# Mask of the compressed units as a TensorE product, their weights applied behind the values, and one z gate job moved

**Profiler page.** How to read it: one execution, slowest core, us unless ns; L and a number is a source line. 1 busy time by engine, 2 the same in 40 slices (tenths; PEclk the granted TensorE clock), 3 DMA queues, 4 the chain that set the end, 5 groups by cost and what they waited for, 6 DMA issues and landing times.

```text
span 703.5 us, 13573 instructions
## 1 busy us (share of the span) xinstructions
PE 662.7 (94%) x5517; PEld 468.0 (67%) x5517; DVE 376.7 (54%) x701; ACT 239.7 (34%) x649; POOL 151.6 (22%) x297
## 2 busy tenths in 40 slices
PE   2999999999999999998998999979899999999996
PEld 1898797999767786655655555556676666664442
DVE  2887876688523511324666676664555544324443
ACT  1021143223200001013675766724333333773211
POOL 7721222100004440000054543421112111000000
PEclk9999999999999999999899999999999999999998
DMA  9999996540014223003540013551766868511121
GB/s 224 313 386 349 377 398 237 188 170 1 1 28 128 61 90 99 1 1 104 235 185 2 1 46 137 181 198 51 269 208 224 289 221 282 187 51 54 60 95 55
DMA packets 39874, 108.79 MB, mean 155 GB/s; under 512 B 6556, under 2 KB 19915, under 8 KB 39717
## 3 DMA queue, kind: packets, MB, share of 16 engines
q1 hardware_dynamic: 29352, 56.87, 23.4%
q0 software_dynamic: 9280, 50.34, 20.5%
q10 hardware_dynamic: 1181, 0.72, 0.4%
HBM read 102.58 MB, written 11.59 MB: 162 GB/s over the span
## 4 chain that ended last, share of the span: by engine, by line
PE 88%; DVE 6%; ACT 3%; issue 1%; DMA 1%; POOL 0%; POOLq 0%; ACTq 0%; DVEq 0%
PE ps L1000 19%; PE ps L1193 9%; PE ps L1493 8%; PE ps L1158 8%; PE ps L1330 5%; PE ps L1219 4%; PE ps L1267 4%; PE ps L1243 4%; PE ps L1411 3%; PE ps L1395 3%; PE ps L1343 2%; DVE top L2253 2%; PE ps L1356 2%; PE ps L948 2%; PE ps L1222 1%
## 5 line engine op out<-in xcount | busy, mean ns | idle before, releaser
L1000 PE MATMUL ps<-xd,w 128*128 128x192 f32 (+1 forms) x512 | 94.9, 329 | 0.1
L1000 PEld LDWEIGHTS ps<-xd,w 128*128 128x128 f32 x512 | 85.5, 192 | 1.7 <-DVE xd L1902 1.5
L1894 DVE STREAM_TRANSPOSE xt<-cache 128x768 f32<-128x768 f32 x64 | 62.2, 973 | 27.7 <-PE ps L1000 26.1
L1193 PE MATMUL ps<-wcols,hT 128*128 128x384 f32 (+1 forms) x192 | 65.4, 497 | 0.0
L1330 PE MATMUL ps<-zw,hT 128*128 128x256 f32 x256 | 63.5, 388 | 1.6 <-ACT z_gate L1748 0.9
L1902 DVE TENSOR_TENSOR xd<-xt 128x768 f32<-128x768 f32 x64 | 58.7, 917 | 2.7 <-PE ps L1000 2.7
L2153 DVE TENSOR_REDUCE peak<-ps 128x2 f32<-128x1024 f32 (+3 forms) x48 | 39.4, 822 | 33.9 <-PE ps L1222 33.8
L1493 PE MATMUL ps<-w_o,mixT 128*128 128x512 f32 x128 | 55.8, 594 | 0.0
L1000 PE MATMUL ps<-xt,w_both 128*128 128x192 f32 x256 | 54.9, 338 | 0.5 <-DVE xt L1894 0.5
L1711 ACT ACTIVATE probs<-ps,peak 128x512 f32<-128x512 f32 (+3 forms) x96 | 49.8, 525 | 16.1 <-DVE peak L2153 15.2
L1193 PEld LDWEIGHTS ps<-wcols,hT 128*128 128x128 f32 x192 | 36.0, 190 | 25.5 <-issue 9.5
(11 more groups left out here) (360 smaller groups left out, 1045.2 us busy)
## 6 DMA issues: line engine op xcount, KB each, us to landing
wcols<-in_w_ada SPq DMA_DIRECT2D x6, 2048.0 KB, 12.0
win_rows<-in_state_win_kv SPq DMA_DIRECT2D x8, 768.0 KB
out<-in_state_win_kv SPq DMA_DIRECT2D x1, 6048.0 KB
zw<-in_w_in SPq DMA_DIRECT2D x4, 1024.0 KB, 6.5
wcols<-in_w_in SPq DMA_DIRECT2D x2, 1536.0 KB, 9.9
w_o<-in_w_out SPq DMA_DIRECT2D x1, 3072.0 KB, 10.6
w<-in_phi_w SPq DMA_DIRECT2D x16, 128.0 KB, 5.2
x_rows<-in_x_prompt SPq DMA_DIRECT2D x1, 2048.0 KB, 16.9
```

What stands on the lines that cost most here:

```text
L1000: last = pe.matmul(out, w[:, k, :], x[:, k * G:(k + 1) * G, 0:width], start=(s == 0 and k == 0), stop=(s == JP - 1), skip_group_check=True)
L1193: last = pe.matmul(ps[:, job_bank[j], 0:width], hT[:, c, t * P:(t + 1) * P], w[:, c, col:col + width], **flags)
L1894: dve.transpose(xt[n % NXT][:].rearrange("p x e (s c) -> p (e s) x c", c=32), rows).then_inc(rows_turned, 1)
```

**Starting point.**

| what | us |
|---|---|
| median of 3 runs | 706.38 (705.92 to 706.53) |
| the profiled execution, its time / its span | 705.21 / 703.5 |
| busy: TensorE / VectorE / ScalarE / GpSimd | 662.7 / 376.7 / 239.7 / 151.6 |
| chain that ended last: TensorE / VectorE / ScalarE | 88% / 6% / 3% |
| VectorE, add mask L2143, 128x248 (mean) | 0.40 |
| VectorE, maximum L2148 / subtract L2149 / sum L2176, 128x496 | 0.67 / 0.68 / 0.67 |
| VectorE, scaling of probabilities L2181, 128x496 | 0.67 |
| VectorE, product out of PSUM L2190, 128x256 (mean) | 0.42 |
| ScalarE, copy of the compressed values L1723, 128x512 (mean) | 0.59 |
| ScalarE, exponential of a compressed unit L1708 | 0.62 |

**Reference program.**

```python
s = jnp.einsum('btgrd,bngd->btgrn', q, comp[:, :, 0]) * scale
p = _masked_softmax(s, (cend[None, :] <= qpos[:, None])[None, :, None, None, :])
o_c = jnp.einsum('btgrn,bngd->btgrd', p.astype(q.dtype), comp[:, :, 1])
...
o = g[..., 0:1] * o_c + g[..., 1:2] * o_s + g[..., 2:3] * o_w
```

**Modification.** Compressed units: the mask is a bf16 tile, and one product of it with the identity matrix per PSUM bank opens the accumulation that the scores then add to. VectorE takes the maximum straight from PSUM and writes scores minus maximum. The multiplication with gate over sum is taken off the probabilities; TensorE transposes the plain exponentials, and VectorE multiplies the values in PSUM with gate over sum on the way to `nsa`, in place of ScalarE's copy. ScalarE copies key 3 behind the exponential of the first unit instead of in front of the loop. The z gate: `Z_LEAD` is 1, and request 4 (`DB - 4`) has two solid jobs, as request 6 had already; the jobs between keep their order and stand one place earlier.

```diff
--- before.py
+++ after.py
@@ -122,7 +122,7 @@
         new_mask = own("new_mask", [TS, 2, TS], BF16)
         causal = own("causal", [P, P], BF16)
         ident_b = own("ident_b", [P, P], BF16)
-        cmp_mask = own("cmp_mask", [P, NT, PC])
+        cmp_mask = own("cmp_mask", [P, NT, PC], BF16)
         cmp_any = own("cmp_any", [P, NT])
         NVEC = 3 * KC + KC + KC
         PER = 2 * 2 * QT
@@ -383,11 +383,11 @@
             return sum(1 for b in range(DB) if (b + 1) * JP + LAYER_AT < n)
 
         NZ = len(Z_BLOCKS) * (NT + 1)
-        Z_LEAD = 2
+        Z_LEAD = 1
         z_solid, z_split = [], []
         k = Z_LEAD
         for b in range(DB):
-            z_solid.append([k, k + 1] if b == DB - 2 else [k])
+            z_solid.append([k, k + 1] if b in (DB - 4, DB - 2) else [k])
             k = z_solid[b][-1] + 1
             z_split.append([k])
             k += 1
@@ -461,7 +461,6 @@
         heads_weighed = sem("heads_weighed")
         heads_added = sem("heads_added")
         cmp_added = sem("cmp_added")
-        cmp_made = sem("cmp_made")
         pcomp_v_zero = sem("pcomp_v_zero")
         scores = sem("scores")
         peaks = sem("peaks")
@@ -1205,6 +1204,10 @@
                 if n >= 2:
                     pe.wait_ge(probs_made, n - 1)
                 if kind == "cmp":
+                    for h in range(2):
+                        pe.matmul(ps[:, b + h, 0:R // 2 * NT * PCW].rearrange("p (m t n) -> p m t n", t=NT, n=PCW)[:, :, :, 0:PC],
+                                  ident_b[:], cmp_mask[:].unsqueeze(1).to_broadcast([P, R // 2, NT, PC]),
+                                  start=True, stop=False, skip_group_check=True)
                     for mm in range(R // 2):
                         for tt in range(NT):
                             for h in range(2):
@@ -1212,7 +1215,8 @@
                                 parts = slice(h * d, (h + 1) * d)
                                 last = pe.matmul(ps[:, b + h, at0:at0 + PC],
                                                  qT[parts, g * (R // 2) + mm, tt * P:(tt + 1) * P],
-                                                 pcomp_k[parts, g * PC:(g + 1) * PC], start=True, stop=True)
+                                                 pcomp_k[parts, g * PC:(g + 1) * PC], start=False, stop=True,
+                                                 skip_group_check=True)
                 else:
                     for h in range(2):
                         parts = slice(h * d, (h + 1) * d)
@@ -1226,10 +1230,7 @@
             def turn_probs(n):
 
                 kind, g, m, t, s = units[n]
-                if kind == "cmp":
-                    pe.wait_ge(cmp_made, cmp_upto[n])
-                else:
-                    pe.wait_ge(probs_made, n + 1)
+                pe.wait_ge(probs_made, n + 1)
                 if n >= 1:
                     pe.wait_ge(probs_out[0], n)
                     pe.wait_ge(probs_out[1], full_upto[n - 1])
@@ -1690,8 +1691,6 @@
             act.wait_ge(job_out[1], count[1])
             act.activation(gates[:, 0:NT], kv[:, 0:NT, 2 * KV:], ACT.Sigmoid)
             act.activation(gates[0:NS, NT], kv[0:NS, NT, 2 * KV:], ACT.Sigmoid).then_inc(gates_made, 1)
-            copy_keys(act, act.copy, 3)
-
             for n in range(NU + 4):
                 if 2 <= n < NU + 2 and units[n - 2][0] == "full":
                     t = units[n - 2][3]
@@ -1713,16 +1712,12 @@
                                                   accum_out=total[:, m, t, s, h:h + 1])
                     last.then_inc(probs_made, 1)
                 if n == 0:
+                    copy_keys(act, act.copy, 3)
                     copy_keys(act, act.copy, 4)
                 if 3 <= n < NU + 3:
                     kind, g, m, t, s = units[n - 3]
                     done = full_upto[n - 3] // 2 + 2 * cmp_upto[n - 3]
-                    if kind == "cmp":
-                        for half in range(2):
-                            act.wait_ge(values, done - 1 + half)
-                            act.copy(nsa[:, 2 * half:2 * half + 2, g * R * d:(g + 1) * R * d],
-                                     ps[:, 6 + half, :].rearrange("p (t c) -> p t c", t=2)).then_inc(cmp_added, 1)
-                    elif s == 1:
+                    if s == 1:
                         act.wait_ge(values, done)
                         act.copy(heads_t[(full_upto[n - 3] // 2 - 1) % 2][:].rearrange("p s q -> p (s q)"), ps[:, 6, 0:2 * P])\
                            .then_inc(heads_out, 1)
@@ -2133,21 +2128,21 @@
                     b = n % 2 * 2
                     if kind == "cmp":
                         every = probs[n % 2][:, 0].rearrange("p (a n) -> p a n", n=PCW)
-                        rows = every[:, :, 0:PC]
                         if n >= 2:
                             dve.wait_ge(probs_turned, n - 1)
                         dve.memset(every[:, :, PC:PCW], 0.0)
                         dve.wait_ge(scores, n + 1)
+                        own_step.done(dve.tensor_reduce(
+                            cshift[:].rearrange("p (h a) -> p h a", h=2),
+                            ps[:, b:b + 2, 0:R // 2 * NT * PCW].rearrange("p h (a n) -> p h a n", n=PCW)[:, :, :, 0:PC], AX, ALU.max))
                         for h in range(2):
                             by_head = every.rearrange("p (t h) n -> p h t n", h=R)
+                            most = cshift[:, h * R // 2 * NT:(h + 1) * R // 2 * NT].rearrange("p (m t) -> p m t", t=NT)
                             last = dve.tensor_tensor(
                                 by_head[:, h:R:2, :, 0:PC],
                                 ps[:, b + h, 0:R // 2 * NT * PCW].rearrange("p (m t n) -> p m t n", t=NT, n=PCW)[:, :, :, 0:PC],
-                                cmp_mask[:].unsqueeze(1).to_broadcast([P, R // 2, NT, PC]), ALU.add)
-                        own_step.done(last)
-                        own_step.done(dve.tensor_reduce(cshift[:], rows, AX, ALU.max))
-                        dve.tensor_tensor(rows, rows, cshift[:].unsqueeze(2).to_broadcast([P, NT * R, PC]), ALU.subtract)\
-                           .then_inc(peaks, 1)
+                                most.unsqueeze(3).to_broadcast([P, R // 2, NT, PC]), ALU.subtract)
+                        last.then_inc(peaks, 1)
                     else:
                         dve.wait_ge(scores, n + 1)
                         dve.tensor_reduce(peak[n % 2][:], ps[:, b:b + 2, 0:(t + 1) * P], AX, ALU.max, negate=True)\
@@ -2178,8 +2173,6 @@
                     gate = gates[:, 0:NT, 3 * R * g:3 * R * (g + 1)].rearrange("p t (h a) -> p t h a", a=3)[:, :, :, 0]
                     own_step.done(dve.tensor_tensor(cshare[:].rearrange("p (t h) -> p t h", h=R),
                                                     cshare[:].rearrange("p (t h) -> p t h", h=R), gate, ALU.mult))
-                    dve.tensor_tensor(rows, rows, cshare[:].unsqueeze(2).to_broadcast([P, NT * R, PC]), ALU.mult)\
-                       .then_inc(cmp_made, 1)
                 if n == 2:
                     copy_keys(dve, dve.tensor_copy, 5)
                 if n >= 4 and n - 4 < NU and units[n - 4][4] == 1:
@@ -2191,6 +2184,18 @@
                                       ps[:, 7, 0:2 * P].rearrange("p (h s c) -> p h s c", h=2, c=d),
                                       share[j % 2][:].rearrange("p s h -> p h s").unsqueeze(3).to_broadcast([P, 2, 2, d]),
                                       ALU.mult).then_inc(heads_weighed, 1)
+                if n >= 3 and n - 3 < NU and units[n - 3][0] == "cmp":
+                    g = units[n - 3][1]
+                    done = full_upto[n - 3] // 2 + 2 * cmp_upto[n - 3]
+                    for half in range(2):
+                        dve.wait_ge(values, done - 1 + half)
+                        for tt in range(2):
+                            a0 = (2 * half + tt) * R
+                            last = dve.tensor_tensor(
+                                nsa[:, 2 * half + tt, g * R * d:(g + 1) * R * d].rearrange("p (h c) -> p h c", c=d),
+                                ps[:, 6 + half, tt * R * d:(tt + 1) * R * d].rearrange("p (h c) -> p h c", c=d),
+                                cshare[:, a0:a0 + R].unsqueeze(2).to_broadcast([P, R, d]), ALU.mult)
+                        last.then_inc(cmp_added, 1)
 
             for c in range(2):
                 dve.wait_ge(gate_turned, c + 1)
```

**Effect.** Change in run time: -0.69%.

| | before | after |
|---|---|---|
| median, us (lowest to highest, runs) | 706.38 (705.36 to 709.08, 5) | 700.34 (699.44 to 703.85, 5) |
| ratio, 95% interval | | 0.9931 (0.9908 to 0.9954) |
| profiled execution, time / span | 705.21 / 703.5 | 703.85 / 702.1 |
| first compressed product to the gate's transposes | 139.3 | 132.1 |
| from there to the first request's scores | 9.85 | 7.18 |

The account below looks back on a forecast made before the run. TensorE was taken as busy nearly all the time in attention. Attention gains 3.2 - 1.1 - 0.5 = 1.6 us and the z job 0.4 us: 706.4 - 1.6 - 0.4 = 704.4 us, 8 times in 10 between 702.6 and 706.6 us.

Parts of the forecast that it names:

- the scaling: Attention, compressed units: TensorE's three waits for VectorE's scaling of the probabilities, 3.2 us together, go; 0.5 us allowed against it.
- the mask: Attention: two mask products on TensorE for each compressed unit, estimated at 0.4 us, cost 1.1 us in all.
- The first unit gains little: First compressed unit: ScalarE copies a key after its exponential; only about 0.2 us of the scaling wait counted there.
- the 0.5 us allowed for VectorE's 1.7 us of products: Attention: VectorE scales values in four products, 1.7 us, with a later maximum queued behind; 0.5 us allowed as cost.
- The z job: Gate job moved from before the first request to request 4: 2.8 us gained, 2.4 us given back, 0.4 us left.
- The way to the slower side: Attention: VectorE, waiting in order for values, delays next maxima and exponentials; 1.7 us for each of three units, about 709 us.

**Why the prediction was wrong.**

Forecast were 704.4 us (702.6 to 706.6), 2.0 us faster; measured were 700.34 us, ratio 0.9931 (0.9908 to 0.9954), 4.9 us faster. The direction was right, the size was not.

**The main cause of the gain is in the attention stage, which took 132.1 us in place of 139.3.** The stage runs from the first compressed product to the transposes of the gate behind the last unit. Three edits made its gain up; each was taken back alone, and the stage times are those of one profiled execution each. Putting the copy of key 3 back in front of ScalarE's loop costs 3.6 us of that stage (135.7 us; the whole kernel 703.50 us, ratio 0.9975, interval 0.9958 to 0.9992, clear of the 0.9908 to 0.9954 of the kernel after). Putting gate over sum back on the probabilities costs 2.8 us (134.9 us; 702.64 us, ratio 0.9961, interval 0.9936 to 0.9987, which overlaps). Putting the mask back on VectorE costs 1.3 us (133.5 us), which the whole time did not resolve (700.33 us). The three sum to 7.7 us, against 7.2 us. The forecast had 1.6 us for this stage: nothing for the key copy (3.6 measured), 3.2 - 0.5 = 2.7 us for the scaling (2.8 measured) and -1.1 us for the mask (+1.3 measured). So the key copy is the larger part of the miss and the mask the rest.

**The step that failed most: "The first unit gains little, because ScalarE now copies a key after its exponential instead of before it."** The moved copy was put at no gain. It was the largest single gain. Before, ScalarE idled 2.33 us until TensorE had transposed the key, copied it until 331.56 us, and only then loaded the exponential's table for 1.28 us; the exponential started at 332.87 us, 4.2 us after the compressed scores were done (328.68 us), and TensorE waited 2.5 us. With the copy moved, the table is loaded ahead of the data and the exponential starts 1.5 us after the scores (331.36 to 332.89 us in the trace after); TensorE then stops for 0.8 us there, for the transposed key, and not for the exponential. Moving the copy alone in the kernel before cut the first unit from 15.41 to 12.49 us. The forecast had counted only the 0.2 us that this unit had in the wait for the scaling, and had not asked what held the exponential. The Trainium skill, "ScalarE: Activation LUTs", section "What ACT_TABLE_LOAD costs", gives about 1,283 ns for the load, and the trace agrees with 1.28 us; the 1,380 ns that the same section adds for a drain do not show, as the exponential started at 332.87 us, 0.01 us behind the load.

**Missed with it: the clock.** Behind that stop TensorE's granted clock was at 1.2 GHz for 6.8 us, in the very rows where the first unit's transposes and values run. Eight transposes took 1.71 us instead of 1.06, eight value products 2.78 instead of 1.97. The page's row of granted clock gave a sign of it, an 8 among nines in the slice from 334.2 to 351.8 us (6.8 us at half speed in 17.6 us leave 0.81; the only other 8 is in the last slice); the forecast made no use of that row, and priced waits only, nothing that follows a wait. Moving the key copy alone in the kernel before kept the clock at full there. How the gain divides between the shorter stop and the clock is not separated; where the lower clock lasted 3.4 us in place of 6.8, in the kernel before with only the z job moved, the first unit took 14.54 us in place of 15.41.

**Right in mechanism and net size: the scaling.** The wait of 3.2 us was forecast as removed, and it was; weights on the probabilities again bring 1.44 us back for each of the second and third unit. Small errors partly cancel in the net, which is luck. The 0.2 us of the first unit were not won (12.19 us, and 12.11 us with the weights back on the probabilities). And the 0.5 us allowed for VectorE's 1.7 us of products on the values did not show: in the trace after, the maximum that is queued behind them starts 0.08 us after its scores are complete (341.96 against 341.88 us).

**Wrong sign: the mask on TensorE.** It was booked as 1.1 us of cost. Its products took 0.39 us in the trace for each unit, as estimated. But VectorE passes from two additions, a maximum and a subtraction (0.74, 0.67 and 0.68 us) to a maximum and two subtractions (0.68 and 0.74 us), 0.67 us less. What VectorE does next comes earlier by that: the copy out of PSUM for which the transposes of a full unit wait. That wait was 1.04 us at each of the second and third compressed units (2.1 us in all) and is 0.33 us after. The profile put it down to ScalarE's compressed exponential, which ends 0.1 us after the copy; the code has no such wait there. Net, the traces show a gain of 0.4 to 0.5 us for each unit. The forecast had left this wait out.

**The z job: nearly as forecast on its own, worse in company.** 2.7 us won in front of the first request (2.8 forecast) and 2.4 us lost behind it (2.4 forecast, and request 4, which got the second job, took 20.64 us in place of 18.25); alone on the kernel before it gave 704.47 us, ratio 0.9998 (0.9979 to 1.0017). In the kernel after, the profiled execution lost 6.1 us behind the first request's start. It has a stop of 2.83 us without a recorded releaser in request 2, and 3.4 us at 1.2 GHz behind it. Less its stop that request took 19.68 us, against 18.24 us in the kernel before with the z job moved alone (its stop: 0.59 us), so the lower clock cost 1.44 us. With the 2.24 us by which its stop is longer, that is the 3.7 us by which 6.1 exceeds 2.4. With the z job put back they are gone (a stop of 0.51 us is left) and the kernel took 698.73 us, ratio 0.9913 (0.9874 to 0.9953) against 0.9931 (0.9908 to 0.9954); that the z job's move costs time is likely by the traces and not shown by the times.

**The way to the slower side**, VectorE in order holding up the next maxima, did not occur: in the trace after the maxima behind the products start within 0.1 us of their scores at all three compressed units.

**The prediction's sums** hold but for two roundings: three times 0.4 us of mask products is 1.2 and not 1.1 us (1.17 measured), and 475.93 - 473.04 is 2.9 and not 2.8 us (2.67 measured). Neither matters beside the miss.

**What stays open.** The stop without a releaser comes where DMA is full (share 1.03, 403 GB/s). One transfer of an instruction queue lies between 508 and 509 us in the trace after, within the stop. All eight traces have one near this place of request 2; in the seven with a stop it lies within the stop or up to 2.5 us ahead of it. Where the DMA share in its microsecond was 0.84 to 0.97 (the three kernels with the z job in its old place) the stops were 0 to 0.51 us; where it was 1.02 to 1.09 (the five with the job moved) they were 0.59 to 2.83 us. The Trainium skill, "Runtime: NRT & Kernel Launch", section "Instruction fetch mechanics", says that an engine's sequencer fetches its instructions in 16 KiB blocks through a DMA queue of its own. By that rule a late block would stop TensorE alone; the transfer of 0.02 MB fits, but the profile does not say for which engine it was, and no run took the DMA load away, so this is argued and not shown. Nor is it known how much of it the other executions of the kernel after had: their spans were 697.7, 697.7, 698.6 and 699.8 us, against 702.1 in the profiled one.

**What to carry to other kernels.**

Before a wait is priced, ask what the engine that ends it was itself waiting for, and put work that waits for a third engine behind the step that gates everyone, not in front; a table load then hides in idle time. Check a wait's named releaser against the waits in the code: here the profile named ScalarE's exponential where a copy on VectorE was meant, and that copy is why a shorter list of work on VectorE paid. Read the granted clock in windows of 2 us around every stop of TensorE: the stop of 2.5 us here carried a second bill in the products behind it. Gate over sum can be multiplied into the values instead of the probabilities where VectorE has slack then, which takes it out of the path between exponential and transpose.

**What the runs showed of the hardware.**

- A stop of about 2.5 us, behind which the clock fell to 1.2 GHz, occurred at the same place in all three kernels with the early key copy, and in none of the five with the late one (their stops there were 0.8 to 1.5 us). At the lower level it stayed 6.8, 6.8 and 3.4 us, the last in a kernel whose code there was the same as in the first.
- The same 2.0 us stop in request 1 was followed by 3.4 us at the lower clock in one trace (before with the key copy moved), and by none in two others (before, and after with the z job put back). In request 2, stops of 1.10, 1.40 and 2.83 us were followed by 3.4 us at the lower clock and one of 2.02 us by none. So the length of a stop did not decide it alone, and a gain at one stop can partly return at the next: the profiled execution of the kernel before with the key copy moved won 2.9 us in unit 0 and lost 1.4 us in request 1.
- What 3.4 us at the lower clock cost: the request in which they lay, less its stop, took 19.68 us (stop of 2.83), 19.68 us (1.40) and 19.83 us (1.10), against 18.24 us (0.59) and 18.27 us (2.02) where the clock stayed at full, so 1.4 to 1.6 us. In request 1 it was 1.4 us (19.91 against 18.53 us).
- ScalarE's table load does not wait for the data of its exponential: it ended 1.56 us before the exponential's own wait did (327.17 + 1.28 = 328.45, against 330.01 us).
